# Unused matrix products written into the waits of TensorE, and one score step moved, in a hybrid decoder layer on eight cores

## Chip, cores and metric

The kernel runs on one Trainium2 chip, on all 8 of its NeuronCores at once. Each core computes 64 of the 512 tokens; no core waits for another. The metric is the device time of the slowest core in microseconds (us). Engines are named as in the profile: PE is TensorE (PEld its weight loads), DVE VectorE, ACT ScalarE, POOL GpSimd, SP SyncE, which issues the weight transfers.

## The reference

One layer of a decoder: a modulated norm, three token mixers (sparse attention with an index score and a top-k mask, a state-space layer, gated linear attention), their merge, an output projection, and a gated convolutional feed-forward part. What matters for this change:

```python
def adaln(c, w, b):
    m = jax.nn.silu(c) @ w + b
    shift, scale, gate = jnp.split(m[:, None, :], 3, axis=-1)

shift, scale, gate = adaln(c, mix_mod_w[l], mix_mod_b[l])
h = rmsnorm(x, mix_pre_g[l]) * (1.0 + scale) + shift
proj = h @ w_in                      # u, q, k, v, index heads, gates ...
# index score of the attention, 8 heads:
dots = jnp.einsum('bqhd,bsd->bqhs', qib, kif)
score = jnp.einsum('bqh,bqhs->bqs', wb, jax.nn.relu(dots))
# state-space layer: powers of a complex diagonal, 64 blocks of 8 steps
...
x = x + gate * rmsnorm(y, mix_post_g[l])
shift, scale, gate = adaln(c, ffn_mod_w[l], ffn_mod_b[l])
h = rmsnorm(x, ffn_pre_g[l]) * (1.0 + scale) + shift
y = conv_ffn(h, ffn_w_up[l], ffn_conv_w[l], ffn_conv_b[l], ffn_w_down[l])
```

Everything is in float32, and every core recomputes what it needs of the earlier tokens.

## The kernel before

The program is written by hand, one instruction stream per engine, with semaphores between them. Nothing reorders it: an instruction that waits holds up all that stands behind it on its engine. All weights are streamed as panels of 1 MB (128 partitions x 2048 floats) into 16 places of on-chip memory; SP issues the transfer into a place when TensorE has used the panel that stood there before.

The places that the change touches, in order of time:

- **Modulation.** `silu(c) @ w` has one row. `gemv_panel` does it for one panel with four products of 32 columns of `cpad` against 512 columns of weights (in the profile `bank<-ring,cpad`). ACT copies the row out (`gemv<-bank`, semaphore `mod_rows`), and `mod_columns` turns it into columns with four products of one column each (`bank<-ones,gemv`). DVE then adds the bias (L1118), makes `pre` (L1123) and writes the modulated input `hT` (`whole`, L1131). ACT rounds it to `h_hi`, DVE makes the rest `h_lo` (L1144) and the rest of the weights (L1141), and `u_block` multiplies them: for each of 4 blocks `k` of a panel and 4 groups of channels `a`, three products of 512 columns. While PE does the modulation, DVE makes tables for the state-space layer (L1008 to L1014, a complex product in six instructions).
- **Index score.** In the slab of the keys, PE does `dots(h)` after each group of channels, for 8 heads. ACT takes the relu (`dots_relu`, L778) into one of two buffers `relu[h % 2]`, so the relu of head h waits until DVE's `score(h - 2)` (L1189) has been done (`score_mul`). Between two relus ACT also copies out the keys and, after that of head 4, the columns of the folded product 1 (`fmod<-bank`), without which PE may not start `rows_of(2, 0)`, the next row product into the same bank. DVE in the meantime builds `ph`, the powers, by doubling: steps m = 1, 2, 4, 8, 16, 32, each a complex product of 16 x m columns (L1008 to L1014), and a squaring (L1223 to L1228). The step that writes from 256 columns is m = 16.
- **States.** `states(1)` on PE writes two banks; the second of them must first have been read by DVE, which multiplies the first states by `ph` (L1250 to L1253).
- **Late norms.** After the output projection `sums` adds the squares over the cores' halves of a row (products `bank<-stat,mb` of one column), with the last two panels of `f7` between (`rows_of(7, 0)` and `(7, 1)`). Then DVE and ACT make the second norm, PE transposes it (`turn`, L1646, `ident,r_kv`), does `folded(7)` (`gemv,ones`) and starts the feed-forward panels (`up`).

Eight PSUM banks hold the results: `acc(n)` is one of four, `side(n)` one of three, and `slow` the last. `acc_free(n)` waits until the bank's last contents have been copied out. `ident` is the 128 x 128 identity matrix in SBUF, `mm` a plain product.

Of the kernel before, what the change touches and what calls it, by code (L numbers as in the profile page):

```python
# [16 lines left out]
P = 128  # L17
T = 512
D = 1024
NT = T // P  # L20
# [57 lines left out]
MOD_PANELS = [PAN["mod"] + 2 * m + i for m in MOD_SLABS for i in range(2)]  # L78
# [113 lines left out]
def build_program(nc):  # L192
# [19 lines left out]
    with ctx:  # L212
# [34 lines left out]
        ident = sb("ident", [P, P])  # L247
# [16 lines left out]
        bank = [ctx.enter_context(nc.psum_tensor(f"bank{i}", [P, 512], F32)) for i in range(8)]  # L264
# [121 lines left out]
        def acc(n):  # L386
            return bank[n % 4]

        def side(n):
            return bank[4 + n % 3]  # L390

        slow = bank[7]
# [610 lines left out]
        def _(dve):  # L1003
# [208 lines left out]
                src = (pc, ps)  # L1212
            st.do(dve.tensor_copy(rho, mag.unsqueeze(2).broadcast_to([P, GP, NM])))
            for m in (1, 2, 4, 8, 16, 32):
                if m == 32:
                    for h in range(2, 5):
                        score(h)
                t = [r_tmp[:, 512 * i:512 * i + GP * m].rearrange("p (g m) -> p g m", g=GP) for i in range(4)]
                a = [ph[:, cc, :, 0:m] for cc in range(2)]
                b = [s.unsqueeze(2).broadcast_to([P, GP, m]) for s in (pc, ps)]  # L1220
                cmul(ph[:, 0, :, m:2 * m], ph[:, 1, :, m:2 * m], *a, *b, t)
                if m < 32:
                    st.do(tt_(S[20], pc, pc, ALU.mult))  # L1223
                    st.do(tt_(S[21], ps, ps, ALU.mult))
                    st.do(tt_(S[22], pc, ps, ALU.mult))
                    st.settle()
                    st.do(tt_(pc, S[20], S[21], ALU.subtract))
                    st.do(ts(ps, S[22], 2.0, None, ALU.mult))  # L1228
                st.settle()
# [98 lines left out]
            n = ACC["gr"]  # L1328
# [187 lines left out]
        def _(pe):  # L1516
            def mm(dst, w, moving, start, stop, signal=None, **kw):
                ins = pe.matmul(dst, w, moving, start=start, stop=stop, **kw)  # L1518
                if signal is not None:
                    ins.then_inc(signal, 1)  # L1520

            def acc_free(n):
                if n >= 4:
                    acc_copied(pe, n - 4)
# [124 lines left out]
            def gemv_panel(p, dst):  # L1649

                half = GEMV.index(p) % 2
                if p < PAN["f7"]:
                    panel_here(pe, p)
                    w = panel(p, BW)
                else:
                    late_here(pe, ("f7", half))
                    w = late_at(("f7", half)).rearrange("p (k n) -> p k n", n=BW)
                for g in range(GROUPS):
                    mm(dst[GW * g:GW * g + GW, :], cpad[:, 4 * half + g], w[:, g], half == 0, half == 1,
                       gemv_used if g == GROUPS - 1 else None, skip_group_check=True)  # L1660
# [7 lines left out]
            def rows_of(i, half):  # L1668

                if half == 0:  # L1670
                    slow_copied(pe, SLOW[f"rows{i}"] - 1)
                gemv_panel(PAN[f"f{i}"] + half, slow)
# [18 lines left out]

            every = slice(0, BW)


            def mod_rows_of(j):

                if j == 3:
                    pe.wait_ge(mod_rows, 1)
                for half in range(2):
                    gemv_panel(MOD_PANELS[2 * j + half], side(j))  # L1700

            def mod_columns(j):
                pe.wait_ge(mod_rows, j + 1)
                gemv_columns(gemv[:, j % 2], slow, 4 * MOD_SLABS[j], mod_cols)

            pe.wait_ge(consts, 5)
            for tt in range(NT):
                pe.wait_ge(x_in[tt], 16)
                pe.wait_ge(x_scaled, tt + 1)
                for b in range(2):  # L1710
                    n = ACC["x"] + 2 * tt + b
                    acc_free(n)
                    for k in range(4):
                        ins = pe.transpose(acc(n)[:, P * k:P * k + P], xtok[:, tt, BW * b + P * k:BW * b + P * k + P], ident[:, :])
                    ins.then_inc(acc_done, 1)
            pe.wait_ge(c_silu, 1)
            mod_rows_of(0)
            gemv_panel(MOD_PANELS[2], side(1))
            mod_columns(0)
            gemv_panel(MOD_PANELS[3], side(1))  # L1720
            mod_columns(1)

            def u_block(half, k, a):

# [305 lines left out]
            def sums(n, first, count, done):  # L2030

                pe.wait_ge(y_sq, done)
                side_free(n)
                for b in range(count):
                    mm(side(n)[:, b:b + 1], same[b][:, :], stat[:, first + b:first + b + 1], True, True,
                       side_done if b == count - 1 else None)

            rows_of(7, 0)
            sums(SIDE["norm"], 32, 2, 2)
            rows_of(7, 1)  # L2040
            sums(SIDE["norm"] + 1, 20, 2, 4)
            for b, (src, count) in enumerate(((h2n, 4), (h2n_h, 2))):
                pe.wait_ge(h2_norm, b + 1)
                turn(ACC["h2T"] + b, src, count)
# [128 lines left out]
```

## Time and profile before

| | us |
|---|---|
| three runs | 417.73, 418.58, 433.1 |
| median | 418.58 |
| the profiled execution, its own time | 419.83 |
| its span on the slowest core (core 5) | 418.1 |
| spans of the eight cores | 413.5 to 418.1 |
| TensorE busy, share of the span | 387.1, 93% |
| VectorE busy | 216.3, 52% |
| ScalarE busy | 156.9, 38% |
| GpSimd busy | 64.2, 15% |

The profile is that of one execution, and its rows are those of core 5 unless a line says otherwise. Its own time is 1.73 us more than its span. A float32 product appears as two MATMUL records, so x8 are four products; a record's end is modelled, and the distance between two starts says more of the pace than its length. The granted clock is a share of TensorE's full 2.4 GHz; 0.50 is 1.2 GHz.

### The profile page before, as it was taken

How to read it: one execution, taken by the hardware profiler on the slowest of the kernel's cores; microseconds unless marked ns; L12 is line 12 of the kernel's file. 1: busy time of each engine (PE TensorE's matmuls, PEld its weight loads, DVE VectorE, ACT ScalarE, POOL GpSimd, SP SyncE). 2: the span in 40 equal slices, each digit the busy share in tenths (PEclk: the TensorE clock that was granted, in tenths of full speed). 3: DMA queues.
4: the chain of work that ended last, by engine and by line, in shares of the span. 5: the costliest groups of instructions: out<-in, count | busy, mean ns of one | idle time of the engine just before them, and what ended most of it. 6: DMA issues, size and time to landing. Idle time of an engine off the chain costs nothing.

```text
span 418.1 us, 6758 instructions; the slowest of 8 cores (413.5 to 418.1 us)
## 1 busy us (share of the span) xinstructions
PE 387.1 (93%) x2693; PEld 215.7 (52%) x2693; DVE 216.3 (52%) x568; ACT 156.9 (38%) x293; POOL 64.2 (15%) x94
## 2 busy tenths in 40 slices
PE   0768999999799999999999999999996999999994
PEld 0535676777477665876633444555333333444531
DVE  1679399999998999963103210132313302334631
ACT  3833154542321114372246335553123204433730
POOL 1000325104006014748200000001400000000000
PEclk9966999999899999999999999999998799999999
DMA  7999996208846979363979999999999999999941
GB/s 195 308 345 325 332 324 223 103 0 169 234 121 215 279 259 288 135 230 113 294 212 319 333 342 334 348 302 319 330 328 335 324 314 344 332 332 347 311 168 25
DMA packets 21599, 109.66 MB, mean 262 GB/s; under 512 B 2336, under 2 KB 2480, under 8 KB 13888
## 3 DMA queue, kind: packets, MB, share of 16 engines
q1 hardware_dynamic: 19168, 103.03, 75.7%
q0 software_dynamic: 2256, 6.05, 6.0%
q8 instruction: 21, 0.34, 0.3%
q10 hardware_dynamic: 144, 0.15, 0.2%
q14 instruction: 10, 0.08, 0.1%
HBM read 106.47 MB, written 1.57 MB: 258 GB/s over the span
## 4 chain that ended last, share of the span: by engine, by line
PE 73%; DVE 13%; DMA 7%; issue 2%; ACT 2%; POOL 1%; SPq 1%; DVEq 0%; ACTq 0%
PE bank L1518 69%; DMA ring<-panels 7%; POOL ring_r L509 1%; PE bank L2070 1%; PE bank L1980 1%; PE bank L1646 1%; DVE r_tmp L1158 1%; DVE r L1163 1%; DVE r_tmp L1009 1%; DVE r_tmp L1008 1%; ACT r_tmp L913 1%; DVE r_tmp L1010 1%; DVE r_tmp L1011 1%; DVE r_tmp L1161 1%; DVE r L1164 1%
## 5 line engine op out<-in xcount | busy, mean ns | idle before, releaser
L1518 PE MATMUL bank<-h_hi_r,highs_r 128*128 128x512 f32 x80 | 34.0, 425 | 2.6 <-ACT h_hi_r L663 2.1
L1493 DVE SCALAR_TENSOR_TENSOR r_tmp<-r_u,cols_sb,r_tmp 128x64 f32<-128x64 f32 x88 | 20.9, 282 | 28.7 <-ACT r_tmp L976 27.2
L1518 PE MATMUL bank<-h_lo_r,highs_r 128*128 128x512 f32 x80 | 32.4, 406 | 0.1
L1518 PE MATMUL bank<-r,r_kv 128*32 128x256 f32 (+2 forms) x256 | 31.1, 449 | 0.6 <-ACT r_kv L663 0.6
L1518 PE MATMUL bank<-ring,r_s 128*32 128x256 f32 (+2 forms) x192 | 30.7, 472 | 0.0
L1518 PE MATMUL bank<-highs_r,h_hi_r 128*128 128x512 f32 (+1 forms) x72 | 28.4, 395 | 0.0
L663 ACT ACTIVATE r_ph<-bank 128x512 f32<-128x512 f32 (+2 forms) x21 | 10.8, 520 | 44.3 <-PE bank L1518 30.2
L1518 PE MATMUL bank<-highs_r,h_lo_r 128*128 128x512 f32 (+1 forms) x72 | 27.3, 379 | 0.0
L1518 PE MATMUL bank<-ring_r,h_hi_r 128*128 128x512 f32 (+1 forms) x72 | 27.2, 378 | 0.0
L1518 PE MATMUL bank<-ring,cpad 128*32 128x512 f32 x152 | 21.8, 652 | 5.8 <-DMA ring<-panels 3.4
L1518 PE MATMUL bank<-h_hi_r,ring_r 128*128 128x512 f32 x64 | 25.4, 396 | 0.2 <-DVE ring_r L1141 0.2
L509 POOL TENSOR_TENSOR ring_r<-ring,highs_r 128x512 fp32r<-128x512 f32 x16 | 21.2, 1354 | 23.2 <-ACT highs_r L663 23.2
L1518 PE MATMUL bank<-r_kv,r_ph 128*128 128x64 f32 (+2 forms) x96 | 23.7, 385 | 0.0
L663 ACT ACTIVATE highs_r<-ring 128x2048 fp32r<-128x2048 f32 (+1 forms) x12 | 17.7, 1479 | 15.8 <-DMA ring<-panels 15.8
L1401 DVE CUSTOM_DVE_ANT_0 r_tmp<-bank,mb 128x512 f32<-128x512 f32 x8 | 5.5, 691 | 33.4 <-PE bank L1518 33.4
L1518 PEld LDWEIGHTS bank<-r,r_kv 128*32 128x32 f32 (+2 forms) x256 | 13.2, 123 | 17.4 <-issue 13.6
L1518 PEld LDWEIGHTS bank<-h_hi_r,highs_r 128*128 128x128 f32 x80 | 15.8, 197 | 12.3 <-issue 8.0
L1518 PEld LDWEIGHTS bank<-ring,r_s 128*32 128x32 f32 (+2 forms) x192 | 11.5, 127 | 18.7 <-issue 16.8
L663 ACT ACTIVATE gemv<-bank 128x512 f32<-128x512 f32 x12 | 7.2, 597 | 37.0 <-PE bank L1518 30.9
L1518 PE MATMUL bank<-ring,r_kv 128*32 128x256 f32 (+1 forms) x168 | 20.9, 468 | 0.0
L663 ACT ACTIVATE r_kv<-bank 128x512 f32<-128x512 f32 (+1 forms) x16 | 9.2, 582 | 28.6 <-PE bank L1518 28.1
L1518 PEld LDWEIGHTS bank<-h_lo_r,highs_r 128*128 128x128 f32 x80 | 15.7, 196 | 4.2 <-DVE h_lo_r L1144 0.7
(356 smaller groups left out, 714.1 us busy)
## 6 DMA issues: line engine op xcount, KB each, us to landing
ring<-panels SPq DMA_DIRECT2D x48, 1024.0 KB, 13.6
r<-panels SPq DMA_DIRECT2D x24, 1024.0 KB, 23.0
h_hi<-panels SPq DMA_DIRECT2D x8, 1024.0 KB, 23.2
h_lo<-panels SPq DMA_DIRECT2D x8, 1024.0 KB, 22.0
highs<-panels SPq DMA_DIRECT2D x8, 1024.0 KB, 23.0
r<-x SPq DMA_DIRECT2D x4, 512.0 KB, 8.9
u_dram<-r_u POOLq DMA_DIRECT2D x1, 1024.0 KB, 5.6
r_u<-u_dram POOLq DMA_DIRECT2D x8, 128.0 KB, 9.5
```

Of the source, the lines that this page charges most:

```text
L509: eng.tensor_tensor(low_at(p)[:, cut], panel_at(p)[:, cut], high_at(p)[:, cut].bitcast(F32), ALU.subtract).then_inc(signal, 1)
L663: act.activation(dst, src, ACT.Copy, scale=scale).then_inc(signal, 1)
L913: act.activation((junk, junk_h)[i], src, ACT.Square, accum_out=stat[:, first + i:first + i + 1]).then_inc(y_sq, 1)
L1008: st.do(tt_(t[0], ar, br, ALU.mult))
L1009: st.do(tt_(t[1], ai, bi, ALU.mult))
L1010: st.do(tt_(t[2], ar, bi, ALU.mult))
L1011: st.do(tt_(t[3], ai, br, ALU.mult))
L1158: st.do(tt_(t[0], cT[:, 0], ar, ALU.mult))
L1161: st.do(tt_(t[3], cT[:, 1], ar, ALU.mult))
L1401: dve.tensor_tensor_reduce(logit[:, i % 2], side(n)[:, :], mb, -(DH ** -0.5), 3.0e38, ALU.add, ALU.min, amax[:, i:i + 1]).then_inc(side_ou ...
L1493: stt(cb[:, j % 2, r, q], uT[:, j % 2, r, q, 2 - back:2 - back + OWN], col("conv_w", (2 - back) * 2 * NF + ch), cb[:, j % 2, r, q], ALU.mu ...
L1518: ins = pe.matmul(dst, w, moving, start=start, stop=stop, **kw)
```

## The change

It has two parts. The first adds `in_between`, which multiplies the identity by the identity into a bank that nobody reads before it is written anew, 38 products in all: 3 ahead of the transposes of the last quarter of x, 3, 9, 2, 2 and 8 between the steps of the first modulation panels, and 7 and 4 around the second `sums` of the late norms. Before some of them PE waits for the bank with `acc_free`. `mod_rows_of`, used once, is written out. The second part moves `score(2)` on DVE from ahead of the step m = 32 to ahead of the step m = 16; heads 3 and 4 stay.

```diff
             for m in (1, 2, 4, 8, 16, 32):
-                if m == 32:
-                    for h in range(2, 5):
+                if m == 16:
+                    score(2)
+                elif m == 32:
+                    for h in range(3, 5):
                         score(h)
...
+            def in_between(bank, count):
+
+                for _ in range(count):
+                    mm(bank[:, 0:P], ident[:, :], ident[:, :], True, True)
...
                 pe.wait_ge(x_scaled, tt + 1)
+                if tt == NT - 1:
+                    in_between(slow, 3)
...
             pe.wait_ge(c_silu, 1)
-            mod_rows_of(0)
+            gemv_panel(MOD_PANELS[0], side(0))
+            in_between(slow, 3)
+            gemv_panel(MOD_PANELS[1], side(0))
+            in_between(slow, 9)
             gemv_panel(MOD_PANELS[2], side(1))
             mod_columns(0)
+            n = ACC["u"]
+            acc_free(n)
+            in_between(acc(n), 2)
             gemv_panel(MOD_PANELS[3], side(1))
+            in_between(acc(n), 2)
             mod_columns(1)
+            in_between(acc(n), 8)
...
             rows_of(7, 1)
+            acc_free(ACC["h2T"])
+            in_between(acc(ACC["h2T"]), 7)
             sums(SIDE["norm"] + 1, 20, 2, 4)
+            in_between(acc(ACC["h2T"]), 4)
```

PE among the first modulation panels, before. Row 2 holds panels 0, 1 and 2, row 4 panel 3; the `ones,gemv` rows are `mod_columns`, and the last row is the first product of `u_block`:

```order
1 L1714 MATMUL bank<-ident,r 128x128 x32
2 L1518 MATMUL bank<-ring,cpad 32x512 x12
3 L1518 MATMUL bank<-ones,gemv 128x1 x4
4 L1518 MATMUL bank<-ring,cpad 32x512 x4
5 L1518 MATMUL bank<-ones,gemv 128x1 x4
6 L1518 MATMUL bank<-h_hi_r,highs_r 128x512
```

The same stretch after, from panel 0 on; `bank<-ident` are the added products:

```order
4 L1520 MATMUL bank<-ring,cpad 32x512 x4
5 L1520 MATMUL bank<-ident 128x128 x3
6 L1520 MATMUL bank<-ring,cpad 32x512 x4
7 L1520 MATMUL bank<-ident 128x128 x9
8 L1520 MATMUL bank<-ring,cpad 32x512 x4
9 L1520 MATMUL bank<-ones,gemv 128x1 x4
10 L1520 MATMUL bank<-ident 128x128 x2
11 L1520 MATMUL bank<-ring,cpad 32x512 x4
12 L1520 MATMUL bank<-ident 128x128 x2
13 L1520 MATMUL bank<-ones,gemv 128x1 x4
14 L1520 MATMUL bank<-ident 128x128 x8
15 L1520 MATMUL bank<-h_hi_r,highs_r 128x512
```

Nothing changed its place; products were put between.

DVE around the doubling steps 16 and 32, before: the squaring, the step of 256 columns, and the three scores ahead of the step of 512 columns:

```order
258 L1228 TENSOR_SCALAR sc<-sc 128x16
259 L1008 TENSOR_TENSOR r_tmp<-r_ph,sc 128x256 [waits vstep]
...
264 L1014 TENSOR_TENSOR r_ph<-r_tmp 128x16x16
...
269 L1228 TENSOR_SCALAR sc<-sc 128x16
270 L1189 SCALAR_TENSOR_TENSOR work<-r_kv,iw,work 128x512 [waits score_mul,side_out0,vstep]
271 L1189 SCALAR_TENSOR_TENSOR work<-r_kv,iw,work 128x512 [waits score_mul,side_out1]
272 L1189 SCALAR_TENSOR_TENSOR work<-r_kv,iw,work 128x512 [waits score_mul,side_out2]
273 L1008 TENSOR_TENSOR r_tmp<-r_ph,sc 128x512
```

After:

```order
258 L1230 TENSOR_SCALAR sc<-sc 128x16
259 L1189 SCALAR_TENSOR_TENSOR work<-r_kv,iw,work 128x512 [waits score_mul,side_out0,vstep]
260 L1008 TENSOR_TENSOR r_tmp<-r_ph,sc 128x256
...
265 L1014 TENSOR_TENSOR r_ph<-r_tmp 128x16x16
...
270 L1230 TENSOR_SCALAR sc<-sc 128x16
271 L1189 SCALAR_TENSOR_TENSOR work<-r_kv,iw,work 128x512 [waits score_mul,side_out1,vstep]
272 L1189 SCALAR_TENSOR_TENSOR work<-r_kv,iw,work 128x512 [waits score_mul,side_out2]
273 L1008 TENSOR_TENSOR r_tmp<-r_ph,sc 128x512
```

One score stands eleven instructions earlier, with the same waits.

PE at the late norms, before (`r,cpad` are the panels of `f7`, `stat,mb` the sums):

```order
600 L1518 MATMUL bank<-r,cpad 32x512 x4
601 L1518 MATMUL bank<-stat,mb 128x1 x2
602 L1518 MATMUL bank<-r,cpad 32x512 x4
603 L1518 MATMUL bank<-stat,mb 128x1 x2
604 L1646 MATMUL bank<-ident,r_kv 128x128 x6
605 L1518 MATMUL bank<-gemv,ones 1x512
606 L1518 MATMUL bank<-ring,r_kv 64x512 x8
```

After:

```order
610 L1520 MATMUL bank<-stat,mb 128x1 x2
611 L1520 MATMUL bank<-r,cpad 32x512 x4
612 L1520 MATMUL bank<-ident 128x128 x7
613 L1520 MATMUL bank<-stat,mb 128x1 x2
614 L1520 MATMUL bank<-ident 128x128 x4
615 L1648 MATMUL bank<-ident,r_kv 128x128 x6
616 L1520 MATMUL bank<-gemv,ones 1x512
```

Seven products stand ahead of the second sums and four behind them.

## Rows read from the trace of the kernel before

**Rows 1.** View of the cores: span and mean granted TensorE clock.

```profile
core 5: 418.1 us, clock 0.971
core 7: 415.7 us, clock 0.974
```

**Rows 2.** The page's chain that ended last, by engine.

```profile
PE 73%; DVE 13%; DMA 7%; issue 2%; ACT 2%; POOL 1%; SPq 1%; DVEq 0%; ACTq 0%
```

**Rows 3.** Timeline of PE, 0 to 50 us: start, length, operation [idle before, releaser].

```profile
23.64 1.07 PE L1518 MATMUL bank<-ring,cpad 128*32 128x512 f32 x8 [2.67 <-DMA ring<-panels]
...
26.51 1.93 PE L1518 MATMUL bank<-ring,cpad 128*32 128x512 f32 x8
29.16 1.87 PE L1518 MATMUL bank<-ones,gemv 128*128 128x1 f32 x8 [0.72 <-ACT gemv L663]
33.09 0.77 PE L1518 MATMUL bank<-h_hi_r,highs_r 128*128 128x512 f32 x1 [2.07 <-ACT h_hi_r L663]
...
34.46 0.80 PE L1518 MATMUL bank<-h_lo_r,highs_r 128*128 128x512 f32 x1
...
38.79 1.07 PE L1518 MATMUL bank<-r,cpad 128*32 128x512 f32 x8
...
41.96 0.39 PE L1518 MATMUL bank<-h_hi_r,highs_r 128*128 128x512 f32 x1
42.19 0.39 PE L1518 MATMUL bank<-h_hi_r,r_r 128*128 128x512 f32 x1
```

**Rows 4.** Timeline of DVE, 8 to 52 us.

```profile
29.47 0.42 DVE L1014 TENSOR_TENSOR r_s<-r_tmp 128x256 f32<-128x256 f32 x1
31.13 0.17 DVE L1118 TENSOR_TENSOR mod<-bank,cols_sb 128x8 f32<-128x8 f32 x1 [1.24 <-PE bank L1518]
```

**Rows 5.** Stretches of 3 us: busy PE, PEld, DVE, ACT, POOL, clock, DMA share, GB/s.

```profile
24.00:27.00 3.00, 2.87 (x20) 1.85 (x16) 2.76 (x21) 0.00 (x0) 0.00 (x0) 0.63 1.04 336
...
321.00:324.00 3.00, 1.47 (x8) 1.39 (x9) 0.92 (x3) 1.15 (x5) 0.00 (x0) 0.63 0.99 330
...
327.00:330.00 3.00, 3.00 (x12) 0.89 (x10) 1.38 (x2) 0.76 (x2) 0.00 (x0) 0.73 0.97 300
```

**Rows 6.** Timeline of all engines, 105.9 to 110.6 us.

```profile
106.03 0.43 DVE L1008 TENSOR_TENSOR r_tmp<-r_ph,sc 128x256 f32<-128x256 f32 x1
...
108.84 2.46 DVE L1189 SCALAR_TENSOR_TENSOR work<-r_kv,iw,work 128x512 f32<-128x512 f32 x3
109.68 0.60 ACT L778 ACTIVATE r_kv<-bank 128x512 f32<-128x512 f32 x1 [4.99 <-DVE work L1189]
```

**Rows 7.** Timeline of PE, 110 to 260 us; the second row is `states(1)`.

```profile
110.40 1.94 PE L1518 MATMUL bank<-ring,cpad 128*32 128x512 f32 x8 [2.21 <-ACT fmod L663]
...
125.87 2.08 PE L1518 MATMUL bank<-r_u,r 128*64 128x64 f32 x64
```

**Rows 8.** Timeline of DVE, 108 to 235 us.

```profile
124.45 0.68 DVE L1253 TENSOR_TENSOR r_tmp<-bank,r_ph 128x512 f32<-128x512 f32 x1
...
128.07 0.69 DVE L1250 TENSOR_TENSOR r_tmp<-bank,r_ph 128x512 f32<-128x512 f32 x1 [1.51 <-PE bank L1518]
```

**Rows 9.** Timeline of PE on core 7, 102 to 114 us.

```profile
111.17 1.06 PE L1518 MATMUL bank<-ring,cpad 128*32 128x512 f32 x8 [2.09 <-ACT fmod L663]
```

**Rows 10.** Timeline of PE, 300 to 350 us: sums, turn, `folded(7)`, `up`.

```profile
321.45 0.75 PE L1518 MATMUL bank<-stat,mb 128*128 128x1 f32 x4 [1.89 <-ACT r_tmp L913]
323.28 1.54 PE L1646 MATMUL bank<-ident,r_kv 128*128 128x128 f32 x6 [1.08 <-DVE r_kv L1447]
324.75 1.86 PE L1518 MATMUL bank<-gemv,ones 128*1 128x512 f32 x2
326.54 8.38 PE L1518 MATMUL bank<-ring,r_kv 128*64 128x512 f32 x56
```

**Rows 11.** Timeline of PE, 50 to 115 us: products with 128-column weights, 256 and 8 columns.

```profile
65.05 3.61 PE L1518 MATMUL bank<-r,r_kv 128*128 128x256 f32 x16
...
75.37 1.85 PE L1518 MATMUL bank<-r_ph,r_kv 128*128 128x8 f32 x16
```

More of the change, by code:

```diff
@@ L1692, in _ @@
             every = slice(0, BW)
[L1695 to L1700, printed above, removed]
+            def in_between(bank, count):
+                for _ in range(count):
+                    mm(bank[:, 0:P], ident[:, :], ident[:, :], True, True)
             def mod_columns(j):
```

## The prediction, made before the changed kernel was run

> **What bounds the kernel now.** I read the spans first: the slowest core is core 5 with 418.1 us, and core 7 is 2.4 us shorter [rows 1]. The chain that ended last lies for 73% on PE and for 13% on DVE [rows 2]. So a microsecond taken off PE's path is a microsecond off the end, unless DVE or a transfer stands right behind it. The question at each place is therefore who is next.
>
> Then I looked where PE waits or runs slowly. There are three places. (1) Around the first modulation panels PE waits 2.67 us for a panel, 0.72 for ACT and 2.07 for `h_hi` [rows 3]. After the first of these waits its clock falls: over 24 to 27 us the mean granted clock is 0.63, a mixture of 1.00 and 0.50 [rows 5]. The reader sees the price in the same rows: a modulation panel takes 1.07 us at 23.64 and 1.93 us at 26.51 [rows 3]. (2) At 110.40 PE has waited 2.21 us, and the next panel again takes 1.94 us instead of some 1.07 [rows 3, 7]. (3) At the late norms PE waits 1.89 and 1.08 us [rows 10], and the clock is low in parts of 321 to 330 us [rows 5].
>
> **Part 1, the price of an added product.** No row shows the identity times the identity. The nearest are eight products with 128-column weights: with 256 moving columns they take 3.61 / 8 = 0.45 us each, so half as many columns cost 0.23; with only 8 columns they still take 1.85 / 8 = 0.23 us [rows 11]. Both ends meet at 0.23 us at the full clock, which I take. At the low clock it is about 1.87 times that, from 5 products in a row against rows further on: the block of u took (38.79 - 34.46) / 10 = 0.43 us a product when low, and 42.19 - 41.96 = 0.23 when full [rows 3]. So 0.43 us each then.
>
> The rows say that weight loads lie under the stream, since the product of 256 columns costs hardly more than its stream would. The Trainium skill (TensorE: Matmul & The Clock Gate, "Measured speedup vs the span model") says that a weight load overlaps with products in flight only when it goes to other row groups; the added products fill all rows, so by that rule each would pay load and stream one after the other, which for these rows is 0.23 + 0.23 = 0.46 us. The sum would then be 38 x 0.46 = 17.5 us of products in place of 8.7, and some of it would stick out of the waits. This trace does not agree with it for this form, as 0.45 us for 256 columns leaves no room for a load in series.
>
> **Part 2, the first modulation panels.** The nine products behind panel 1 take 9 x 0.23 = 2.1 us and lie in the wait of 2.67 us [rows 3]: nothing. The three before it and the three ahead of the transposes (0.7 us each) lie in waits of the same kind; where a core's wait is shorter they cost up to 0.2. What they may do is keep the clock. If it stays full, panel 3 starts at 26.51 as before and takes 1.07 instead of 1.93 us; its two products lie beside ACT's copy (0.72 us of wait); the columns start at 26.51 + 1.0 + 0.72 = 28.2 and take some 1.0 instead of 1.87 us [rows 3]. PE is done at 29.2 instead of 31.0, 1.8 us earlier. But DVE is next: its tables end only at 29.47 + 0.42 = 29.9, where it now waits 1.24 us for PE [rows 4]. So `mod` is made at 29.95 instead of 31.13: **1.2 us** gained, and 0.6 lost to DVE. The eight products behind the columns (8 x 0.23 = 1.8 us, to 31.1) end before `h_hi`, which came 33.09 - 31.13 = 1.96 us after `mod` and so now comes at 31.9: nothing.
>
> The first block of u took 38.79 - 33.09 = 5.7 us. At the full clock the first three products still wait for DVE's halves, up to 34.46 - 33.09 = 1.4 us, and the ten from the third on take 10 x 0.23 = 2.3 us [rows 3]: 3.6 us, so **2.1 us** gained. Behind it PE is at the full clock already and never waits before the next columns, which release DVE for the second half: DVE moves by the same 3.3 us. Bounds of this part: 0 if the clock falls as now, 3.9 if DVE did not stand in the way.
>
> **Part 3, the moved score.** Today the relu of head 4 cannot start before `score(2)` has freed its buffer: DVE starts the scores at 108.84, ACT's relu follows at 109.68, the copy behind it on ACT's queue releases PE at 110.40 after 2.21 us [rows 6, 7]. With the score ahead of the step that starts at 106.03 [rows 6], it ends at about 106.03 + 0.75 = 106.8 (one of three takes 2.46 / 3 = 0.82 at most), the relu is done at 107.4 and the copy at 107.6. PE comes to its panel at 110.40 - 2.21 = 108.2: no wait is left. On PE alone this is 2.2 us, and with the panel at 1.07 instead of 1.94, and the slow products behind it, some 3.5 us. DVE pays nothing: the score is moved, not added, and its three neighbours keep their total. What stands behind the moved score on DVE is the step m = 16, later by 0.7 us, and `score(3)`, whose relu buffer frees head 5, due only at 111; scores 3 and 4 then start at the time of today's second. No queue of SP or POOL is passed.
>
> But DVE does not move with PE here; it is busy from 108 us without a gap until it waits 1.51 us for `states(1)` at 128.07 [rows 8]. `states(1)` in turn may write its second bank only when DVE has read the first states, by 124.45 + 0.68 = 125.1 [rows 8]. With its second half (2.08 / 2 = 1.0 us [rows 7]) after that, it ends at 126.2 instead of 127.95: 1.75 us on PE, 1.5 on DVE. I take **1.6 us**; bounds 0 and 3.5. On core 7 the clock did not fall there (1.06 us for the panel [rows 9]); with the same cap its gain is about 1.3 less, 0.4.
>
> **Part 4, the late norms.** Seven products are 1.6 us in a wait of 1.89, four are 0.9 in a wait of 1.08 [rows 10]: nothing at the full clock, though only 0.2 to 0.3 us are to spare. If the clock stays full, the sums save 0.1, the transposes 1.54 - 1.54 / 1.87 = 0.7, `folded(7)` 0.85 [rows 10], and the feed-forward products run low only until about 328.6 today (0.54 of the 3 us from 327 on, as (1 - 0.73) / 0.5 [rows 5]), 2.1 us from 326.54, half of which is 1.05. Together **2.7 us**. PE has no wait behind this up to the end, so it arrives in full. A core whose low stretch is shorter saves less, down to 1.5, when the first `up` products already run full.
>
> **Sum.** 1.2 + 2.1 + 1.6 + 2.7 = 7.6 us, so core 5 comes to 418.1 - 7.6 = 410.5. Core 7 has 415.7 - (3.3 + 0.4 + 1.5 to 2.7) = 409.3 to 410.5 and ends beside it, so the slowest of eight stays near 410.5. The profiled execution's own time is 1.73 above its span: 419.83 - 7.6 = 412.2. It stood 1.25 us above the median of 418.58, and I read that as one low stretch more on its slowest core. The median then gives back less, about 7.1: **411.5 us**, 1.7% less.
>
> **The rivals.**
>
> A second fall in the block of u. Between the last filler at 31.1 and the third product at 31.9 + 1.4 = 33.3, PE does only two products of 0.23 us. Before the fall at 321 us it had also waited, 1.89 us, and done little behind that [rows 5, 10]. For: no filler stands between these three products. Against: the wait is one of 0.8 us and two short ones, not 2.67. If it falls, the rest of the block and what follows run low, up to the 2.1 us of part 2. With eight cores one is enough: 411.5 + 1.7 = 413.2.
>
> Only one of the two groups of fillers keeps the clock. Then 2.7 or 2.7 to 3.3 us are missing: 414.5.
>
> The change does not do what it says: the clock falls and rises as before in spite of the fillers. The fillers, now at 0.43 us each in part, eat some of the waits; the moved score alone remains: 418.58 - 1.6 = 417.0.
>
> Slower: fillers paid at the low clock. The clock falls before them, and each takes 0.43 to 0.46 us. Nine take 4.0 us in a wait of 2.67 (+1.4), two behind the first columns are not hidden (+0.9), two more stick out 0.2, eight take 3.6 against 2.07 (+1.5), seven 3.1 against 1.89 (+1.2), four 1.8 against 1.08 (+0.7). That is 5.9, less 1.6 from the score: 418.58 + 4.3 = 422.9. It decides from the point where the clock has fallen before the nine products end. Against it: the clock was still full at 23.64, behind a longer idle time than the change leaves [rows 3].
>
> More than forecast: DVE's cap is softer on the slowest core, or the slowest loses two long low stretches: 409.4.
>
> **How the numbers follow.** Forecast 411.5, own range 410 to 413, chance 0.48. Second fall 0.20. One group only 0.13. No effect of the fillers 0.08. Slower 0.04. More 0.07. The range 409.3 to 416.0 leaves out the no-effect case, the slower one and a tail of the last, 0.16. Faster by over 2% (about what a measurement of this kernel can tell from no change) means below 410.2: the last case and a part of the forecast's lower side, 0.19. Slower by over 2% is above 426.95, more than the slower rival prices; a case of it with the clock low for longer has 0.02. Within 2%: 0.79.
>
> **What would show it.** The profile after should show granted clock 1.00 from the first panels to 51 us, the panel behind the second wait at 1.07 us, L1118 on DVE with no wait for PE, PE's wait for `fmod` gone and in its place 0.8 to 1 us ahead of the slab of v or `states(1)` for DVE, and transposes at the late norms of some 0.85 us. Added products should be 0.23 us apart. The prediction is wrong if they are 0.4 or more, if the clock still falls ahead of 39 us on most cores, or if panels land later than PE now comes for them.

## The result

The changed kernel takes 413.51 us (median of four runs, 412.3 to 414.97), against 418.58 before. The ratio is **0.9876, with an interval of 0.9853 to 0.9899**: 5.2 us less, where 7.1 were forecast, and the forecast of 411.5 lies outside that interval (0.983); the measured time lies just above the forecast's own range of 410 to 413. Measured again beside the experiments, the same kernel gave 0.9868 [0.9825, 0.9911] and 0.9858 [0.9834, 0.9883]. Executions in which the cores of a die ran at a visibly lower clock for reasons outside the kernel are left out here and below; where too few others were left, an experiment has no ratio and is read from its undisturbed cores, or from stretches ahead of the disturbance.

The spans of the profiled execution after; core 5 was the slowest before [rows 1], now it is core 2:

```profile
core 0: 409.5 us, clock 0.994
core 1: 407.9 us, clock 0.996
core 2: 410.5 us, clock 0.994
...
core 5: 408.7 us, clock 0.999
core 6: 409.0 us, clock 0.996
```

The chain that ended last is of the same kind as before [rows 2]:

```profile
PE 71%; DVE 16%; DMA 6%; issue 3%; ACT 1%; SPq 1%; DVEq 0%; ACTq 0%
```

PE on core 5 at the first modulation panels (start, length, operation, idle before and its releaser; answers to [rows 3]):

```profile
20.57 2.27 PE L1520 MATMUL bank<-ident 128*128 128x128 f32 x18
23.15 1.07 PE L1520 MATMUL bank<-ring,cpad 128*32 128x512 f32 x8 [0.31 <-DMA ring<-panels]
...
25.87 1.06 PE L1520 MATMUL bank<-ring,cpad 128*32 128x512 f32 x8
...
27.66 1.05 PE L1520 MATMUL bank<-ones,gemv 128*128 128x1 f32 x8
28.57 2.03 PE L1520 MATMUL bank<-ident 128*128 128x128 f32 x16
31.62 0.47 PE L1520 MATMUL bank<-h_hi_r,highs_r 128*128 128x512 f32 x1 [1.02 <-ACT h_hi_r L663]
32.30 0.51 PE L1520 MATMUL bank<-h_hi_r,r_r 128*128 128x512 f32 x1 [0.21 <-DVE r_r L1141]
...
35.41 1.07 PE L1520 MATMUL bank<-r,cpad 128*32 128x512 f32 x8
```

The panel behind the second wait takes 1.06 us and not 1.93, the columns 1.05 and not 1.87. The first block of u lasts from 31.62 to 35.41, 3.8 us instead of 5.7. One added product appears as two matmuls, so x18 are nine products in 2.27 us. A row's length also holds the modelled end of its last matmul; the price is read from the difference of two rows: nine take 2.27 us and four 1.14 us (at 315.21, below), so one more product costs (2.27 - 1.14) / 5 = 0.23 us.

DVE on core 5 (answers to [rows 4]): the first `mod` addition waits for nothing any more, the second stood at 51.22.

```profile
29.58 0.17 DVE L1118 TENSOR_TENSOR mod<-bank,cols_sb 128x8 f32<-128x8 f32 x1
...
47.85 0.17 DVE L1118 TENSOR_TENSOR mod<-bank,cols_sb 128x8 f32<-128x8 f32 x1 [4.54 <-PE bank L1520]
```

Stretches of core 5 (columns as in [rows 5]; the ninth number is the clock): full at every place where it had fallen.

```profile
24.00:27.00 3.00, 2.88 (x25) 1.71 (x22) 2.75 (x21) 0.00 (x0) 0.00 (x0) 1.00 0.97 339
...
321.00:324.00 3.00, 3.00 (x38) 1.13 (x36) 0.69 (x1) 0.00 (x0) 0.00 (x0) 1.00 0.96 304
327.00:330.00 3.00, 3.00 (x39) 1.28 (x39) 0.00 (x0) 0.98 (x2) 0.00 (x0) 1.00 1.00 330
```

PE on core 5 at the panel that had waited 2.21 us for the `fmod` copy [rows 7], the second f2 panel:

```profile
113.44 1.06 PE L1520 MATMUL bank<-ring,cpad 128*32 128x512 f32 x8 [1.51 <-DMA ring<-panels]
114.44 2.08 PE L1520 MATMUL bank<-r_u,r 128*64 128x64 f32 x64
116.45 1.05 PE L1520 MATMUL bank<-ones,gemv 128*128 128x1 f32 x8
```

The wait for ACT is gone, and in its place PE waits 1.51 us for this panel's **transfer**. The prediction had that only among the things that would make it wrong.

PE on core 5 at the late norms (answers to [rows 10]): no wait but 0.37 us, the transposes take 0.88 us instead of 1.54.

```profile
311.25 0.61 PE L1520 MATMUL bank<-stat,mb 128*128 128x1 f32 x4 [0.37 <-ACT r_tmp L913]
...
312.78 1.83 PE L1520 MATMUL bank<-ident 128*128 128x128 f32 x14
314.74 0.61 PE L1520 MATMUL bank<-stat,mb 128*128 128x1 f32 x4
315.21 1.14 PE L1520 MATMUL bank<-ident 128*128 128x128 f32 x8
316.42 0.88 PE L1648 MATMUL bank<-ident,r_kv 128*128 128x128 f32 x6
317.23 1.02 PE L1520 MATMUL bank<-gemv,ones 128*1 128x512 f32 x2
318.19 3.23 PE L1520 MATMUL bank<-ring,r_kv 128*64 128x512 f32 x14
```

**The span cut at four marks.** To see where the time came from I cut each core's span at the first and second `mod` addition on DVE, the first product of the f7 panels at the late norms on PE (here "f7", 316.54 before on core 5 and 309.83 after) and the first `up` product. Each piece is a difference of two such starts:

```
us                         before, 8 cores        after, 8 cores
start to first mod         30.0 to 32.3           28.1 to 29.6
first to second mod        19.8 to 20.4           18.3 (one core 20.5)
second mod to f7           262.6 to 265.3         261.7 to 263.1
f7 to up                   9.5 to 10.3            8.35
up to the end              90.5 to 91.5           90.5
```

Core 5 had the longest third piece (265.3), a late part of 10.0 + 91.5 = 101.5, again the longest, and so the longest span. It is now 418.1 - 408.7 = 9.4 us shorter, while the mean of the eight spans went from 415.6 to 408.4, 7.2 less. And this execution was a good one: over its four runs the changed kernel has a mean core of 409.4 and a slowest of 411.8.

### The profile page after: what moved, and what is told of

Its sections match the earlier page's. It is cut to its first block, busy times and chain, and to the rows that moved or that the text cites. A ratio compares the mean times of both kernels' runs of the same rounds, so it can differ in the third digit from the quotient of the medians.

```text
span 410.5 us, 6910 instructions; the slowest of 8 cores (407.1 to 410.5 us)
## 1 busy us (share of the span) xinstructions
PE 389.2 (95%) x2769; PEld 221.3 (54%) x2769; DVE 212.8 (52%) x568; ACT 157.1 (38%) x293; POOL 64.3 (16%) x94
## 4 chain that ended last, share of the span: by engine, by line
PE 71%; DVE 16%; DMA 6%; issue 3%; ACT 1%; SPq 1%; DVEq 0%; ACTq 0%
PE bank L1520 68%; DMA r<-panels 6%; DVE work L1189 1%; PE bank L2083 1%; PE bank L1990 1%; PE bank L1648 1%; DVE r_tmp L1158 1%; DVE r_tmp L1008 1%; DVE r_tmp L1011 1%; DVE r L1163 1%; DVE r_tmp L1010 1%; DVE r_tmp L1009 1%; SPq L524 1%; ACT r_tmp L913 1%; DVE r_tmp L1161 1%
## 5 line engine op out<-in xcount | busy, mean ns | idle before, releaser
L1520 PE MATMUL bank<-h_hi_r,highs_r 128*128 128x512 f32 x80 | 33.1, 414 | 1.7 <-ACT h_hi_r L663 1.7
L1520 PE MATMUL bank<-ring,cpad 128*32 128x512 f32 x152 | 20.0, 604 | 1.1 <-DMA ring<-panels 1.0
L1520 PE MATMUL bank<-ring,r_kv 128*32 128x256 f32 (+1 forms) x168 | 19.9, 455 | 0.0
L1520 PEld LDWEIGHTS bank<-highs_r,h_hi_r 128*128 128x128 f32 x72 | 13.5, 188 | 8.3 <-issue 5.1
```

## The experiments

Thirteen runs of ten kernels followed; two of them (e4, e9) are the changed kernel again, and two edits ran twice. The theories: (A) the parts have the forecast's sizes, and something new takes two microseconds back; (B) the parts are smaller than forecast, because they were priced on the unluckiest core of one execution.

**e1: the early products alone**, no moved head, none at the late norms.

```diff
-            in_between(acc(ACC["h2T"]), 7)
-            in_between(acc(ACC["h2T"]), 4)
-                if m == 16: score(2)
-                elif m == 32: score(3), score(4)
+                if m == 32: score(2), score(3), score(4)
```

> The changed kernel with the added products around the first modulation panels alone: none at the late norms, score(2) back ahead of m = 32. Theory A (the added products keep the clock, what is short of the forecast is falls that remain in some executions): DVE's second mod addition comes 3 to 4 us earlier on each core where the clock stays full, the wait of 2.1 us and the fall at 110 and the fall at 320 stay as before, ratio 0.990 to 0.993. Theory B (the products keep the clock but stick out of their waits by 1 to 2 us in all): second mod addition only 1 to 2.5 us earlier with the clock at full, ratio 0.994 to 0.998.

It rests on one execution, 415.81 us, mean core 412.3 against 414.8 before. The profile is of another execution. The first to the second `mod` addition takes 18.2 to 18.3 us on all eight cores, and PE still waits 2.09 to 2.25 us for `fmod`; behind it the clock falls on cores 2, 3 and 7. Core 6 keeps it:

```profile
106.65 1.06 PE L1518 MATMUL bank<-ring,cpad 128*32 128x512 f32 x8 [2.25 <-ACT fmod L663]
```

So the early group gives 2.5 us on the mean core and 2.8 on the slowest, where 3.3 were forecast; with a single execution, each of the two has an error that is not known.

**e2: the late products alone.**

```diff
-                if tt == NT - 1: in_between(slow, 3)
-            in_between(slow, 3)
-            in_between(slow, 9)
-            in_between(acc(n), 2)
-            in_between(acc(n), 2)
-            in_between(acc(n), 8)
(and the scores as in e1)
```

> The 7 and 4 products at the late norms alone. Theory A: clock full from 310 to 330 us on all cores, transposes of the second norm 0.87 us, the up products start 1.5 to 1.8 us sooner after the norm panels than before (before: 10.0 us from the first f7 panel to up on core 5), ratio 0.993 to 0.996. Theory B: the sums or the transposes start later by what sticks out, ratio 0.997 to 1.000.

Ratio 0.9963 [0.9948, 0.9979], 1.5 us [0.9, 2.2]; mean core 1.7 us less. f7 to `up` takes 8.35 to 8.37 us on all cores, so the mechanism is exactly the forecast's, but the size is not its 2.7 us. The reason is in the trace of before. Core 5 and core 0 in stretches of 3 us; the clock is the ninth number:

```profile
317.00:320.00 3.00, 2.19 (x20) 0.68 (x12) 2.09 (x5) 1.17 (x5) 0.00 (x0) 1.00 0.99 324
320.00:323.00 3.00, 0.75 (x4) 0.67 (x4) 0.68 (x3) 1.87 (x6) 0.00 (x0) 0.79 0.99 314
323.00:326.00 3.00, 2.72 (x8) 1.23 (x8) 1.98 (x8) 1.08 (x5) 0.00 (x0) 0.50 1.02 362
326.00:329.00 3.00, 3.00 (x9) 0.88 (x10) 1.76 (x5) 1.76 (x6) 0.00 (x0) 0.57 1.01 318
```

```profile
317.00:320.00 3.00, 1.68 (x7) 1.59 (x8) 0.92 (x3) 0.94 (x4) 0.00 (x0) 0.50 1.01 370
320.00:323.00 3.00, 3.00 (x9) 0.85 (x9) 2.11 (x8) 2.03 (x8) 0.00 (x0) 0.50 1.00 344
323.00:326.00 3.00, 3.00 (x16) 0.84 (x12) 1.38 (x2) 0.83 (x2) 0.00 (x0) 0.95 1.04 318
326.00:329.00 3.00, 3.00 (x40) 1.28 (x38) 0.00 (x0) 0.00 (x0) 0.00 (x0) 1.00 0.99 325
```

On core 5 the clock fell late, at some 321.7 us, and is low up to some 328.6, 2 us into the `up` products that start at 326.54. On core 0 it was low before 317 already and is back at some 323.3, 0.7 us behind its first `up` product. From f7 to the end the eight cores of before took 100.4 to 100.5 (four of them) to 101.5 us (core 5), after 98.9: gains of 1.5 to 2.7, 2.0 on the mean.

**e3: the moved head alone.**

```diff
-                if m == 32:
-                    for h in range(2, 5):
+                if m == 16:
+                    score(2)
+                elif m == 32:
+                    for h in range(3, 5):
                         score(h)
```

> score(2) ahead of m = 16 alone, no added product. Theory A and the forecast: the wait of PE for the fmod copy goes (2.1 us), no fall at 110; a wait of about 0.7 us for the gemv copy comes at folded(2), since that copy stands behind the relu of head 7, which waits for score(5); states(1) 1.3 to 2 us earlier on cores that fell at 110 before, under 1 us on the others; ratio 0.995 to 0.998. Rival: DVE or a transfer takes all of it back, ratio 1.000.

Ratio 0.9994 [0.9953, 1.0035]: 0.3 us, and between 2.0 gained and 1.5 lost; mean core 0.7 us less. The `fmod` wait is gone on every core, six of the eight wait for the transfer instead, 0.55 to 2.12 us. Behind it the clock fell on one of them, core 6, which had waited 1.94 us, and not on core 7, which had waited 2.12. On core 5:

```profile
107.43 1.06 PE L1520 MATMUL bank<-ring,cpad 128*32 128x512 f32 x8
...
115.40 1.06 PE L1520 MATMUL bank<-ring,cpad 128*32 128x512 f32 x8 [0.75 <-DMA ring<-panels]
```

**e4: the changed kernel again**, no edit.

> The changed kernel once more, without any edit, for more executions. Theory A: 411.5 to 415, and over cores and executions a longer span goes with a lower mean clock, about 0.3 to 0.5 us of span for each us at the low clock; the profile shows on some core a fall at the first block of u or at folded(2). If the spans scatter as widely while all clocks read the same, the falls are not the cause.

Ratio 0.9868 [0.9825, 0.9911]. Seven cores waited for the transfer, 0.70 to 3.14 us. Core 3, the slowest together with core 6, and its stretch behind it:

```profile
114.90 1.88 PE L1520 MATMUL bank<-ring,cpad 128*32 128x512 f32 x8 [3.14 <-DMA ring<-panels]
116.71 2.85 PE L1520 MATMUL bank<-r_u,r 128*64 128x64 f32 x64
```

```profile
116.00:119.00 3.00, 3.00 (x56) 2.29 (x54) 2.58 (x4) 2.17 (x2) 0.00 (x0) 0.60 0.83 320
```

The clock falls behind this wait, and core 3 needs 265.2 us from the second `mod` addition to f7, where its neighbours with shorter waits need 261.7 to 262.1.

**e5: the transfer of the second f2 panel ahead of V's first panel** in SP's order.

```diff
-         [PAN["f2"], PAN["v"], PAN["f2"] + 1, PAN["v"] + 1] + panels_of(...)
+         [PAN["f2"], PAN["f2"] + 1, PAN["v"], PAN["v"] + 1] + panels_of(...)
```

> The changed kernel with one edit: SP issues the second panel of f2 ahead of the first panel of v instead of behind it. Theory C (the wait of PE that the moved score removed came back as a wait for the transfer of the second f2 panel, 0.6 to 3.1 us on 13 of 16 core executions): that wait is gone on all cores or under 0.5 us, and the first panel of v, now later, shows as ACT's wait and perhaps as PE's wait ahead of the slab of v. Theory A (only falls of the clock are left over): the wait for the panel stays where it was, since it would come from something else, and the falls are as frequent. Ratio 0.983 to 0.990 under both.

It rests on one execution, 416.91 us, mean core 411.4. The transfer wait is gone on all cores; but V's panel now lands later, ACT makes its highs later (on core 0 after 4.82 us of waiting for the panel, where the changed kernel waited 0.71), and the relu behind them on ACT's queue holds PE for 0.65 to 3.26 us. Core 0:

```profile
111.36 1.91 ACT L663 ACTIVATE highs_r<-ring 128x2048 fp32r<-128x2048 f32 x1 [4.82 <-DMA ring<-panels]
114.30 1.15 PE L1520 MATMUL bank<-r_u,r 128*64 128x64 f32 x32 [1.26 <-ACT r_kv L778]
```

The queue has two panels due at once; the order only chooses who waits.

**e6 and e11: the second f2 panel's product behind the first `states`**, its fold behind the second (the same edit; e6 has no ratio, e11 has).

```diff
-                elif a % 2:
+                elif a % 2 and (half, a) != (1, 3):
                     rows_of(1 + half, a // 2)
@@
             states(0)
-            folded(2)
+            rows_of(2, 1)
@@
                         states(1)
+                        folded(2)
```

> The changed kernel with rows_of(2, 1) behind states(0) and folded(2) behind states(1), so that PE needs the second f2 panel some 2 us later and does not wait for ACT's copy. Theory C: no wait of PE of over 0.5 us for the panel, no fall at 115 to 118 us, the first read of the second states on DVE 75.0 to 75.5 us behind the second mod addition on every core (now 75.1 to 77.9), spans at most 410 on cores that do not fall at the block of u; ratio to before 0.981 to 0.986. Theory A: the same as the changed kernel, 0.987.

> Only the move of the row product of the second f2 panel and its fold, timed. If the transfer wait is the step that was missed, this alone is 0.7 to 1.7 us faster than the changed kernel in the same rounds; if the wait for the lows of V has the same length behind it, the two are equal.

e11: ratio 0.9867 [0.9849, 0.9886], the changed kernel's own within the interval; its mean core is 1.0 us above that of the changed kernel in the same rounds (e9). No transfer wait is left, but PE waits 0.84 to 1.96 us for the lows of V. On core 3:

```profile
116.88 0.47 PE L1520 MATMUL bank<-highs_r,h_hi_r 128*128 128x512 f32 x1 [1.80 <-DVE ring_r L509]
```

The rival holds: a wait of much the same length stands behind, and on three of the eight cores the clock falls there (behind 1.79, 1.87 and 1.95 us).

**e7 and e12: three more products behind the columns and five inside the first group of u** (the same edit; e7 has no ratio, e12 has).

```diff
-            in_between(acc(n), 8)
+            in_between(acc(n), 11)
@@
+                    if half == k == a == 0 and i:
+                        in_between(side(2), 4 - i)
```

> The changed kernel with added products inside the first group of the block of u as well (11 instead of 8 behind the columns, 3 ahead of the second and 2 ahead of the third product). Theory A: no core falls at 33 us any more, where 3 of 16 did; a core without the fall loses nothing; ratio 0.984 to 0.987. Theory B (added products cost time of their own): the first block of u ends 0.5 us later or more on the cores that did not fall, ratio 0.987 to 0.990.

> Only the products moved into the waits of the block of u (11 behind the columns, 3 and 2 inside the first group). In the profiled executions of the changed kernel the core that still fell at 33 us was the slowest or among the two slowest, by 1.5 to 2.2 us. If that second fall holds the slowest core back, no core falls at 33 us here and the ratio to the kernel before is 0.981 to 0.985, under the 0.9858 to 0.9876 of the changed kernel; if the 0.2 to 0.4 us that these products cost every core, and the later waits, take it back, the ratio is 0.985 to 0.988.

e12: ratio 0.9859 [0.9834, 0.9884]. No core falls at 33 us in either, and the first to the second `mod` addition takes 18.4 to 18.9 us: 0.25 more on the mean than at the full clock without them (18.54 against 18.29). The slowest cores of e12 are those with the transfer wait. Core 0 (412.2 us), then core 7 (411.0), which waited 1.94 us and kept the clock:

```profile
114.12 1.94 PE L1520 MATMUL bank<-ring,cpad 128*32 128x512 f32 x8 [2.65 <-DMA ring<-panels]
115.99 3.68 PE L1520 MATMUL bank<-r_u,r 128*64 128x64 f32 x64
```

```profile
115.37 1.07 PE L1520 MATMUL bank<-ring,cpad 128*32 128x512 f32 x8 [1.94 <-DMA ring<-panels]
116.36 2.08 PE L1520 MATMUL bank<-r_u,r 128*64 128x64 f32 x64
```

**e8: all counts doubled**, 76 products for 38.

> The changed kernel with every count of added products doubled (76 instead of 38). Theory A with the price of 0.23 to 0.25 us: what does not fit in a wait sticks out: some 0.5 ahead of the transposes, 0.7 and 1 to 2 us in the panel waits, 1.5 to 2 at the late norms (7 more products in 0.1 us that are left) and 0.9 behind them; spans 3 to 5 us longer, ratio 0.995 to 1.000, clock full. Rival: the products lie almost wholly beside other work even so, ratio under 0.990.

It rests on one execution, 419.31 us; mean core 413.2, 3.8 us above the changed kernel's 409.4. The second 38 products are 38 x 0.23 = 8.7 us of PE, so some 4.9 us of them still lie in waits. Around the first panels and the late norms the clock stays full on all cores; on cores 3 and 7 it still falls behind the transfer waits of 2.03 and 3.15 us, which no product covers. The second 38 only cost.

**e9: the changed kernel, timed beside e10 and e11.**

> The changed kernel itself, beside the next two, so that all three have a clean comparison with the kernel before in the same rounds. Expected 0.985 to 0.990 of the time before, as it was measured twice; PE waits 0.6 to 3.1 us for the transfer of the second f2 panel at 111 to 116 us on most cores. If its gain over the runs reaches the forecast's 1.7 per cent here, the shortfall was an accident of single executions.

Ratio 0.9858 [0.9834, 0.9883], mean core 409.3 against 415.8.

**e10: the edits of e11 and e12 together.**

> Both repairs at once: the row product of the second f2 panel stands behind the first states product and its fold behind the second, and five added products stand at the start of the block of u instead of three fewer behind the columns. If the transfer wait and the second fall of the clock are what the changed kernel loses of its forecast, the second mod addition comes 18.3 to 18.7 us behind the first on every core, the second states addition 75.0 to 75.7 us behind that on every core, no core falls at 33 us, and the slowest core lies 1 to 2 us below that of the changed kernel in the same rounds. Rival: the wait at V's lows (0.9 to 1.9 us in the earlier look) costs as much as the transfer wait did, and the time equals that of the changed kernel within 0.3 per cent.

Ratio 0.9882 [0.9862, 0.9903], the mean core 1.1 us above e9's in the same rounds. PE waits 1.1 to 3.0 us for V's lows or a relu, and the clock falls at 116 to 118 us on four cores. No better than the changed kernel.

**e13: the changed kernel with the head moved back** (the scores as in e1).

> The changed kernel with the third index head back behind the table step: both groups of products without the move. By itself the move was worth 0.0 to 0.7 us, while the forecast has 1.6 us for it. If the forecast's size holds beside the products, this is 0.3 to 0.4 per cent slower than the changed kernel, ratio 0.990 to 0.992, with cores that still fall at 107 to 110 us and their second states addition 76.8 us behind the mod addition; if the move is worth only what it showed by itself, the ratio is 0.986 to 0.989.

Ratio 0.9879 [0.9862, 0.9897], mean core 410.75, beside e12's 410.0 in the same rounds. All cores wait 2.13 to 2.29 us for `fmod`, four fall at 107 us. It lands on the expectation that the move is worth what it showed by itself. The slowest core of this profile, core 1 (412.8 us), is one on which the clock did not fall there.

## Why the prediction missed

**Price of a product.** Right: 0.23 us were taken, 0.23 measured. The Trainium skill's rule on weight loads (TensorE: Matmul & The Clock Gate, "The mechanism", the section ahead of the one that the prediction names), by which 0.46 us would have come out, does not describe these rows. That section also has a load for the background weight buffer pulled ahead of products in flight, and with this the 0.23 us agree.

**First panels and block of u.** Right on core 5: `mod` 1.55 us earlier (1.2 forecast), the piece to the second addition 1.8 shorter (2.1 forecast), together 3.4 for 3.3. Some of the first is the execution and not the change: the panel that PE waits for had landed 0.5 us sooner (23.15 against 23.64). DVE, not PE, sets the first of them, as the missing wait at L1118 shows. Rival 1, the second fall, came true on few cores: at 33 to 38 us on 4 of the 24 of the three profiles of the changed kernel, at 1.5 to 2.2 us each. Core 2, in the profiled execution:

```profile
31.00:33.00 2.00, 0.37 (x2) 0.33 (x2) 1.45 (x3) 1.66 (x4) 0.00 (x0) 1.00 1.01 340
34.00:37.00 3.00, 3.00 (x8) 2.34 (x7) 3.00 (x6) 1.61 (x4) 0.00 (x0) 0.50 1.03 341
```

That made it the slowest of this execution, and core 3 that of e9's. The rival's 413.2 us is close to the measured time, but by luck: e12 takes this fall away on every core and is not faster, and its added products cost 0.25 us on the mean core, so the fall is worth some tenths and not 1.7. Once, on core 0 of e9, the clock also fell at 25.6 us, among the products.

**Moved head.** That PE comes to its panel at 108.2 and "no wait is left" is a step that failed. The copy is no longer late, but the next panel's transfer is, and on 20 of the 24 cores in the three profiles of the changed kernel PE waits for it, 0.2 to 3.1 us. Most of these waits cost little. DVE sets the second states addition, as forecast: with transfer waits of 0.2 to 1.8 us it comes 75.0 to 75.2 us behind the second `mod` addition on all cores but one (75.5). Before, it came at 76.7 to 76.9 us on the four cores that fell at 110 us, core 5 among them, and at 75.2 to 75.4 on the other four: DVE gained 1.5 to 1.8 us on the first, as forecast for core 5, and 0.2 to 0.3 on those of the rest on which nothing fell afterwards. What counts is the clock. In the profiles of the changed kernel and of e12 it fell behind the six longest transfer waits, 2.04 to 3.14 us, behind none of the others there, and once behind a wait of 0.84 us for ACT's copy at the fold. That is no limit: in e3 it fell behind 1.94 us and not behind 2.12, in e11 behind 1.79. Before the change it fell behind the 2.1 to 2.3 us wait for `fmod` on 4 of 8 cores, and on 16 of 32 in the four profiles with the head unmoved (before, e1, e2, e13), against 4 of 24 in those of the changed kernel. From the second `mod` addition to f7 a core without a fall took 262.6 to 263.2 us before and 261.7 to 262.8 after; one with a fall 264.2 to 265.3 before and 263.1 to 266.0 in these profiles. So the move swaps a wait of fixed length for one that swings, at fewer falls: 0.3 us alone (e3), 0.7 on the mean core both there and as e13 less e12, for 1.6 forecast. The profiles give more: this piece takes 263.7 us on the mean of those 32 cores and 262.4 on the mean of the 24, 1.3 us.

**Late norms.** Mechanism right, size wrong: 2.7 us on core 5, measured there as well (101.5 less 98.9, 2.66 unrounded), 2.0 on the mean of the eight cores, but 1.5 [0.9, 2.2] for the kernel (e2). The text gave 1.5 as its lower end and took the upper.

**The sum.** This is the step that carries the error:

```
us                 forecast    alone, slowest core       alone, mean core
early products     3.3         2.8 (e1, one execution)   2.46
moved head         1.6         0.3 (e3)                  0.66
late products      2.7         1.5 (e2)                  1.66
sum                7.6         4.6                       4.78
all three          7.1         5.2, 5.5, 6.0             5.43 (e4), 6.44 (e9)
```

(The slowest-core column is one less the ratio, by the time before; for e1 the difference of spans.) The whole is no less than the parts (on the mean core 0.6 to 1.7 us more), so nothing was lost between them, and A's two microseconds that something new takes back are not needed; the new wait takes its share inside the moved head's term. On core 5 itself the forecast was not too high: its span fell by 9.4 us for 7.6, of which 3.3 lie between the second `mod` addition and f7 (265.3 less 262.0) and 2.7 behind it. The step that failed is the one from core 5 to the kernel's time, that "the slowest of eight stays near 410.5" and only 0.5 us have to be given back. Core 5 alone had both the fall at 110 us and a late low stretch that reaches 2 us into the `up` products: the other three that fell at 110 us took 100.4 to 100.5 us from f7 on, and the three with 101.1 us there had not fallen at 110. This holds for the moved head and the late norms. The early stretch of core 5 was no longer than that of its neighbours (20.1 us between the additions, 19.8 to 20.4 on all), so there the term of 2.1 us was itself too large: 1.8 on core 5. So theory B holds for two of the three terms.

The prediction saw that its execution stood 1.25 us above the median and handed back 0.5. Core 7, which it priced at a late part of 1.5 to 2.7, had 100.5 us from f7 on and gained 1.6. It also ended the sum with the slowest core of one execution after, which indeed came out at 410.5, but from another core and in an execution 1.2 us below its own median.

**Open.** Why the second f2 panel lands late on one core and not on its neighbour was not settled: e5 shows only that the transfers due there compete. Why the clock falls behind one wait and not behind another of the same length is open too, as is why core 1 of e13 was the slowest at the full clock: it needed 264.8 us from the second `mod` addition to f7, where other cores without a fall need 262.7 to 262.8 there. e1, e5 and e8 rest on one execution each. The three ratios of the changed kernel differ by 0.2 points, as much as the moved head is worth.

## What to carry to other kernels

Price a term on the mean of the cores and not on the slowest one of one execution: that core is slowest because several long stalls met on it, and after the change another one takes its place. When a wait is removed, look which transfer was due behind it, as well as which engine. Unused products in a wait kept the clock here and cost next to nothing as long as they ended before what PE waited for; once the falls are gone, more of them only cost.

## What the runs showed of the hardware

A product of 128 moving columns with full weights in fp32 costs 0.23 us more in a row at the full clock ((2.27 - 1.14) / 5), and one of 8 columns costs as much (1.85 / 8 [rows 11]). The granted clock went from 0.969 to 0.974 over the execution before to 0.994 to 0.999 after, and the time fell by 1.2 to 1.4%, the moved head's part included. The length of a wait does not say by itself whether the clock falls: behind 2.1 to 2.3 us for `fmod` it fell on 4 of 8 cores in the profile of before and in e13's, and in e3's it fell behind 1.94 us and not behind 2.12.
